# No state products in a head's first tile, no state update in its last, and no zeroed state

**Trace summary.** The page is one execution under the profiler, slowest core; times in us unless marked ns, Lnnn a source line. Parts: engine busy times, 40 slices in busy tenths (PEclk is TensorE's granted clock), DMA queues, the critical chain, the costliest instruction groups (busy, mean ns, idle before and its releaser), DMA issues.

```text
span 1131.2 us, 22860 instructions; the slowest of 8 cores (1111.5 to 1131.2 us)
## 1 busy us (share of the span) xinstructions
PE 978.7 (87%) x5445; PEld 639.1 (56%) x5445; DVE 590.1 (52%) x1414; ACT 586.5 (52%) x1122; POOL 576.7 (51%) x1437
## 2 busy tenths in 40 slices
PE   1385898998988889899999999889499999999997
PEld 1243676676666666677767666674144444444443
DVE  2643565757646656557657576533144444443333
ACT  4654567677666676666686776643122222222222
POOL 1206676777766777767777776713224444430000
PEclk9998899999989999989999999858799999999999
DMA  8502222223212122222231222105902222203443
GB/s 216 163 23 56 42 45 51 44 50 54 45 42 53 45 50 45 45 45 50 45 59 45 46 49 48 28 6 116 178 5 38 38 38 38 38 1 116 159 155 111
DMA packets 74718, 71.22 MB, mean 63 GB/s; under 512 B 39744, under 2 KB 56928, under 8 KB 74592
## 3 DMA queue, kind: packets, MB, share of 16 engines
q1 hardware_dynamic: 54032, 48.75, 15.3%
q0 software_dynamic: 20560, 21.01, 13.1%
HBM read 71.80 MB, written 18.94 MB: 80 GB/s over the span
## 4 chain that ended last, share of the span: by engine, by line
PE 48%; DMA 15%; DVE 12%; issue 11%; ACT 5%; SPq 4%; POOL 3%; DVEq 1%; ACTq 0%; POOLq 0%
PE p_pb L732 17%; PE p_pb L747 10%; PE p_pb L645 6%; PE p_pb L579 4%; DMA scr_x<-s_Xf 3%; PE p_pb L592 3%; DMA s_wbuf<-wsg 3%; DMA s_UVc<-scr_uv 3%; DMA scr_uv<-s_UVb 2%; SPq L386 2%; DVE s_td L1054 2%; DVE s_Xf L1010 2%; PE p_pb L605 2%; DVE s_Xf L1030 2%; DVE s_UV L1066 1%
## 5 line engine op out<-in xcount | busy, mean ns | idle before, releaser
L732 PE MATMUL p_pb<-s_hT,s_wbuf 128*128 128x512 bf16 x1024 | 225.2, 384 | 15.8 <-DMA s_wbuf<-wsg 15.8
L579 PE MATMUL p_pb<-s_hT,s_wbuf 128*128 128x512 bf16 x768 | 228.6, 395 | 0.5 <-DVE s_AQ L1033 0.5
L480 POOL TENSOR_TENSOR s_tw<-s_Xb,s_UVb 32x15 f32<-32x15 f32 (+7 forms) x480 | 141.2, 294 | 119.7 <-DMA s_Xb<-scr_x 67.1
L483 POOL TENSOR_TENSOR s_UVb<-s_UVb,s_tw 32x15 f32<-32x15 f32 (+7 forms) x480 | 144.8, 302 | 70.0 <-POOL s_tw L480 1.7
L732 PEld LDWEIGHTS p_pb<-s_hT,s_wbuf 128*128 128x128 bf16 x1024 | 101.1, 99 | 139.8 <-issue 21.7
L1066 DVE TENSOR_TENSOR s_UV<-s_UVc,s_diagm 128x512 fp32r<-128x512 f32 x64 | 68.8, 1114 | 121.6 <-DMA s_UVc<-scr_uv 120.9
L524 POOL TENSOR_TENSOR s_acc<-s_Bsb,s_acc 128x512 f32<-128x512 f32 x32 | 40.5, 1265 | 131.0 <-DVE s_xp L1130 131.0
L579 PEld LDWEIGHTS p_pb<-s_hT,s_wbuf 128*128 128x128 bf16 x768 | 63.4, 100 | 48.3 <-issue 10.0
L1119 DVE TENSOR_TENSOR s_xp<-p_pb,s_Csb 128x512 f32<-128x512 f32 x32 | 22.2, 693 | 124.5 <-PE p_pb L732 87.7
L1081 DVE TENSOR_TENSOR s_W<-s_W,p_pb 128x512 fp32r<-128x512 f32 x64 | 44.0, 687 | 53.1 <-PE p_pb L645 52.2
L605 PE MATMUL p_pb<-s_hT,s_wbuf 128*128 128x512 bf16 x256 | 70.4, 384 | 0.0
(11 more groups left out here) (160 smaller groups left out, 2278.7 us busy)
## 6 DMA issues: line engine op xcount, KB each, us to landing
s_wbuf<-wsg POOLq DMA_DIRECT2D x64, 256.0 KB, 4.7
s_xt<-x SPq DMA_DIRECT2D x16, 512.0 KB, 10.1
s_Grow<-scr_g SPq DMA_DIRECT2D x32, 256.0 KB, 3.4
scr_x<-s_Xf SPq DMA_DIRECT2D x32, 256.0 KB, 2.0
s_xr<-x SPq DMA_DIRECT2D x16, 512.0 KB, 4.3
y<-s_yt SPq DMA_DIRECT2D x16, 512.0 KB, 3.5
s_wo<-wout POOLq DMA_DIRECT2D x4, 1024.0 KB, 25.5
s_Xb<-scr_x SPq DMA_DIRECT2D x128, 8.0 KB
```

Of the source, the lines that this page charges most:

```text
L480: own.up(pool.tensor_tensor(out=tw[:, 0:i, i:16], in0=x[:, 0:i, i:i + 1].to_broadcast([32, i, 16 - i]), in1=u[:, i:i + 1, i:16].to_broadca ...
L483: own.up(pool.tensor_tensor(out=u[:, 0:i, i:16], in0=u[:, 0:i, i:16], in1=tw[:, 0:i, i:16], op=ALU.subtract))
L579: i = pe.matmul(bank(key)[:, :], lhsT=w[:, c, col[s]:col[s] + 128], rhs=hT[:, c, blk(tb)], start=(c == 0), stop=(c == 7))
L732: i = pe.matmul(bank(key)[:, :], lhsT=wbuf[n % 2][:, ch, col:col + 128], rhs=hT[:, ch, blk(tb)], start=(ch == 0), stop=(ch == 7))
```

**Starting point.**

| what | value |
|---|---|
| time, median of 3 runs (lowest to highest) | 1133.83 us (1126.59 to 1135.91) |
| time of the profiled execution | 1132.95 us |
| its span, slowest core (core 3) | 1131.2 us |
| spans of the eight cores | 1111.5 to 1131.2 us |
| PE busy, whole span | 978.7 us (87%) |
| PE busy, 130 to 770 us (head part) | 573.66 of 640 us |
| DVE, ACT, POOL busy, whole span | 590.1, 586.5, 576.7 us |
| PE waiting for POOL's zeroing (L460) on core 3, core 4 | 11.3 us, 3.5 us |
| granted clock of PE, mean, core 3, core 4 | 0.951, 0.961 |

**Reference program.**

```python
def step(S, inp):
    qd, w_c, u_c, a_c, ks, gl = inp
    v_new = u_c - jnp.einsum('bhck,bhkv->bhcv', w_c, S)
    o = jnp.einsum('bhck,bhkv->bhcv', qd, S) + jnp.einsum('bhij,bhjv->bhiv', a_c, v_new)
    S = S * jnp.exp(gl)[..., None, None] + jnp.einsum('bhck,bhcv->bhkv', ks, v_new)
    return S, o

S0 = jnp.zeros((Bsz, H, DK, DV), dtype=q.dtype)
_, o = lax.scan(step, S0, xs)        # S after the last chunk is not used
```

**Modification.** The state is zero before a head's first tile, so that tile makes neither the product `Wk` x `S` nor `S` x `qc`; its new state is a copy of the one product `Ks` x `yv`. A head's last tile makes neither that product nor the update of the state. GpSimd's zeroing and its semaphore `s0_ok` are gone, and the counts of bank 6 are adapted. Two waits of DVE that stood on bank 6 or on `S` are now on bank 7's last product.

```diff
 def chain_use(k, j, i):
-    return 5 + i, 4 * k + j
+    return 5 + i, 4 * k + j - i * (k // 4)
...
     def wait_state(h, k, j):
-        if k % 4 == 0 and j == 0:
-            h.wait_ge(s0_ok, k // 4 + 1)
-        elif j:
+        if j:
             wait_chain_read(h, k, j - 1, 1)
         else:
             wait_chain_read(h, k - 1, 3, 1)
...
-            def gram(n):
-                if n % 4 == 0:
-                    yield T * n + SCAN - 0.9
-                    if n:
-                        wait_chain_read(pool, n - 1, 3, 1)
-                    pool.memset(Sst[0][:].bitcast(F32), 0.0).then_inc(s0_ok, 1)
...
 # PE, scan(n), tile t = 4 * (n % 4) + j
-                    pe.matmul(PB[b][:, 0:128], lhsT=W[n % 2][:, j, :], rhs=Vs[:, n % 3, j, :], start=True, stop=False)
+                    i = pe.matmul(PB[b][:, 0:128], lhsT=W[n % 2][:, j, :], rhs=Vs[:, n % 3, j, :], start=True, stop=(t == 0))
                     yield at
                     if j == 0:
                         wait_read(pe, ("WK", n))
-                    wait_state(pe, n, j)
-                    pe.matmul(PB[b][:, 0:128], lhsT=Wk[:, j, :], rhs=s[:], start=False, stop=True).then_inc(full[b], 1)
+                    if t:
+                        wait_state(pe, n, j)
+                        i = pe.matmul(PB[b][:, 0:128], lhsT=Wk[:, j, :], rhs=s[:], start=False, stop=True)
+                    i.then_inc(full[b], 1)
                     yield at + 2.2
-                    b, _ = chain_use(n, j, 1)
                     wait_chain_read(pe, n, j, 0)
-                    wait_chain_free(pe, n, j, 1)
-                    pe.matmul(PB[b][:, 0:128], lhsT=Ks[r][:, j, :], rhs=yv[j % 2][:], start=True, stop=True).then_inc(full[b], 1)
+                    if t < NT - 1:
+                        b, _ = chain_use(n, j, 1)
+                        wait_chain_free(pe, n, j, 1)
+                        pe.matmul(PB[b][:, 0:128], lhsT=Ks[r][:, j, :], rhs=yv[j % 2][:], start=True, stop=True).then_inc(full[b], 1)
...
-                    pe.matmul(PB[7][:, tok(j)], lhsT=s[:], rhs=qc[n % 3][:, tok(j)], start=True, stop=False)
-                    i = pe.matmul(PB[7][:, tok(j)], lhsT=yv[j % 2][:], rhs=AQ[:, r, j, :], start=False, stop=True)
+                    if t:
+                        pe.matmul(PB[7][:, tok(j)], lhsT=s[:], rhs=qc[n % 3][:, tok(j)], start=True, stop=False)
+                    i = pe.matmul(PB[7][:, tok(j)], lhsT=yv[j % 2][:], rhs=AQ[:, r, j, :], start=(t == 0), stop=True)
...
 # DVE, before it writes Ks
                 if n >= 4:
-                    wait_chain_full(dve, n - 4, 3, 1)
+                    dve.wait_ge(full[7], n - 3)
...
 # DVE, scan(n)
-                    wait_state(dve, n, j)
-                    wait_chain_full(dve, n, j, 1)
-                    dve.scalar_tensor_tensor(out=Sst[(t + 1) % 2][:], in0=Sst[t % 2][:].bitcast(F32), scalar=egl[:, hd, t:t + 1],
-                                             in1=PB[b][:, 0:128], op0=ALU.mult, op1=ALU.add).then_inc(read[b], 1)
+                    if t == 0:
+                        if n:
+                            dve.wait_ge(full[7], n)
+                        wait_chain_full(dve, n, j, 1)
+                        dve.tensor_copy(out=Sst[1][:], in_=PB[b][:, 0:128]).then_inc(read[b], 1)
+                    elif t < NT - 1:
+                        wait_state(dve, n, j)
+                        wait_chain_full(dve, n, j, 1)
+                        dve.scalar_tensor_tensor(out=Sst[(t + 1) % 2][:], in0=Sst[t % 2][:].bitcast(F32),
+                                                 scalar=egl[:, hd, t:t + 1], in1=PB[b][:, 0:128], op0=ALU.mult,
+                                                 op1=ALU.add).then_inc(read[b], 1)
```

More of the change, by code:

```diff
@@ L277, in build_nc @@
     tail_ok, dg_ok = sem("tail_ok"), sem("dg_ok")
-    td_ok, dm_ok, ec_ok, qc_ok, nk_ok, pk_ok, sk_ok, xoff_ok, uvb_ok, uv_ok, s0_ok, o2_ok, q2_ok, rn_ok, mix_ok = (
-        sem(n) for n in ("td_ok", "dm_ok", "ec_ok", "qc_ok", "nk_ok", "pk_ok", "sk_ok", "xoff_ok", "uvb_ok", "uv_ok", "s0_ok",
+    td_ok, dm_ok, ec_ok, qc_ok, nk_ok, pk_ok, sk_ok, xoff_ok, uvb_ok, uv_ok, o2_ok, q2_ok, rn_ok, mix_ok = (
+        sem(n) for n in ("td_ok", "dm_ok", "ec_ok", "qc_ok", "nk_ok", "pk_ok", "sk_ok", "xoff_ok", "uvb_ok", "uv_ok",
                          "o2_ok", "q2_ok", "rn_ok", "mix_ok"))
@@ L504, in _ @@
                 pool.memset(xp[s][:, 0:3].bitcast(F32), 0.0).then_inc(tail_ok, 1)
-            play(*[f(n) for n in range(NU) for f in (heads, weights, gram, parts, decayed)])
+            play(*[f(n) for n in range(NU) for f in (heads, weights, parts, decayed)])
             pool.wait_ge(mix_ok, NU)
```

**After the run.** The edit hardly moved the run time (+0.38%).

The changed kernel takes 1137.26 us (median of 20 runs) against 1132.26 us of the kernel before (20 runs): ratio 1.0038, 95% interval 1.0021 to 1.0056. It is slower, by about 4 us. The profiled execution took 1130.51 us, the fastest of the 20, and its slowest core 1128.6 us. The medians are over all runs, while the ratios leave out the runs in which a die's cores ran at a lower granted clock and took longer.

The account below looks back on a forecast made before the run. A loop through several engines was taken as the bound: busy, in-order TensorE beside the diagonal blocks' round trip through DRAM and GpSimd's solve. Of 17 us removed, 9 to 10 absorbed, 7 won: 1133.8 - 7 = 1127 us, range 1118 to 1134.

Parts of the forecast that it names:

- what goes: At heads: TensorE's wait for GpSimd's late zeroing, 11.3 us over eight heads, and 24 products, 6 us, go.
- 7 of 17 us won: Over the eight heads: of 17 us removed, 9 to 10 us absorbed and 7 us won.
- 11.3 us of waits: TensorE's waits for GpSimd's zeroing at each head's first product with the state, 11.3 us over eight heads.
- 6 us of products: Three products of 128 columns per head, 0.25 us apart; 24 of them are 6 us.
- the waits for UV (11.6 us): TensorE's waits for UV beside GpSimd's solve, 11.6 us in all, not all at heads; an earlier TensorE only waits longer.
- The counter-case of the prediction: Idle time collects into one longer UV wait, clock falls in more heads, 2 us each: 1140 us; over 1% slower: 0.04.

**Why the prediction was wrong.**

The prediction was 1127 us, 7 us faster; the kernel became about 4 us slower (1137.26 against 1132.26 us, ratio 1.0038), outside the range of 1118 to 1134 us.

**The main cause of the measured loss is where PE's own program is fetched.** PE's program comes in by DMA in blocks of 16 KB, 256 instructions, one about every 17 to 18 us in the head part. With 64 instructions fewer on PE, two of these blocks moved into the transfers of 256 KB (`scr_x`) by which the diagonal blocks leave for DRAM, in units 20 and 28. These took 4.0 and 4.2 us as the mean of eight cores instead of 2.9 and 2.1 us, because the last of their 144 packets (nine of them in the one read above, in unit 28) started only as the block came to its end. The round trip behind them came late, PE starved, and its granted clock fell to 0.50: on six cores in unit 20 and on seven in unit 28. Up to the next issue of `scr_x` the two units took 5.5 us longer than before (22.8 and 23.3 us instead of 20.8 and 19.8 us), which is the whole loss and more. Two further kernels speak for the place and not the work. The kernel before with all its work, and 206 waits on a semaphore that long had its value at the start of PE's program, took 1.0108 times as long. The changed kernel with 90 such waits had no transfer of 3.8 us or more and took 1.0009 times the kernel before (0.9992 to 1.0026) instead of 1.0038 (1.0021 to 1.0056); the two intervals touch, so here the durations weigh more than the total. With 50 such waits the long transfers went to units 5 and 12, and the time stayed at 1.0041.

**Right: what goes.** GpSimd reached its zeroing late, PE waited for it 11.3 us on the slowest core, and all of that is gone. The 24 products are gone as well.

**The term that was mis-sized: 7 of 17 us won.** The prediction took 11.3 us of waits and 6 us of products, and let 9 to 10 us of them be absorbed by the chain of the solve (the round trip of the diagonal blocks) that runs beside PE. As far as the total shows, all of it was. PE's waits in the head part were 59.7 us before and 59.1 us after (mean of the cores): the 7.0 us for GpSimd turned into 3.5 us more for yv, 2.6 more for UV and 0.6 more for S. With the wait alone taken away, by letting each head's first tile read zeros that are made once, PE still waited 59.3 us and the time was 1.0029 times that of the kernel before, not less. The changed kernel with the 90 waits gives the sum of wait and products: a ratio of 1.0009, so no gain that could be measured. Its interval leaves room for a gain of 0.9 us, not for 7 us. The reasoning step that failed is counting the waits for UV (11.6 us) as the limit of what can be absorbed. They show where PE waited at the time; an earlier PE also waited longer at yv and S. The likely reason, read from the order of the program and not tested: ACT and DVE make these from PE's own products of just before, and with less other work in between, PE is back at them before they are ready.

**Not foreseen: a term outside the sum.** The counter-case of the prediction, given a chance of 0.04, was that idle time collects into the wait for UV, the granted clock falls more often, and the kernel takes 1140 us. In its form that is close to what came: the wait for UV grew from 8.9 to 11.5 us, and the time at a clock of 0.50 between units 2 and 31 from 17.5 to 24.3 us. But its cause is another. The changed kernel with the 90 waits has as long a wait for UV, 11.8 us, with 17.9 us at 0.50 and no loss. Units 20 and 28, those of the late transfers, hold 10.6 of the 24.3 us, against 1.7 us in the kernel before, which is more than the whole growth.

**What stays open.** With waits in the exact places of the removed instructions the changed kernel took 1.0129 times as long as the kernel before, and with zeros made once the kernel before took 1.0029 times as long. Both have far more time at a clock of 0.50 (43.1 and 32.9 us against 17.5 us), and only a part of it lies behind late transfers; why the clock fell there too is not known. That the change is worth nothing in itself rests on the one kernel with 90 waits against the kernel before as it stood. The partner meant for it, the kernel before with 105 such waits, had a long transfer of its own (unit 23, 4.1 us) and came out at 1.0034.

**What to carry to other kernels.**

In a long unrolled kernel whose critical path holds short transfers, adding or taking away a few dozen instructions on a busy engine moves the fetches of its program against these transfers. In this kernel waits that do no work moved the time by 0.3 to 1.1%. Before a change of under 1% is judged, time it at two or three shifts of the same program (met waits where the engine is idle), and look at the durations of the critical transfers unit by unit: a jump at the same unit on all cores is the sign. Compare the time at the lower clock as well: PE's waits can have the same sum in a kernel that is 1% slower. In this case removing 7.0 us of a wait left PE's waits at the same sum. So look at what PE would meet next, and for the chain that runs beside the wait, before it is counted as won.

**What the runs showed of the hardware.**

A transfer of 256 KB to DRAM takes 2.1 us undisturbed. What a 16 KB block of PE's program (q8) does to it depends sharply on when the block starts, measured from the issue of the transfer (all cores of all eight kernels, units 2 to 30):

| block after the issue by | transfers | mean duration |
|---|---|---|
| -2.5 to -1.0 us | 215 | 2.2 us |
| -1.0 to 0 us | 70 | 2.4 us |
| 0 to 0.5 us | 81 | 2.9 us |
| 0.5 to 0.75 us | 8 | 3.2 us |
| 0.75 to 1.25 us | 68 | 4.1 us |

After 1.25 us the durations are mixed, 2.1 to 4.7 us. In all 63 transfers of 3.8 us or more such a block started 0.96 to 2.17 us after the issue, and at least nine of the 144 packets started more than 1.75 us after it; in 29 of them no block of q14 was there. Of the transfers that met no block of q8 (from 1 us before the issue to the end), those that met one of q14 (8 KB) took 2.2 us on average, 61 of 640 of them 2.6 us or more and none 3.8 us; the 877 that met neither took at most 2.5 us.

A delay costs the kernel more than itself. Over all eight kernels and cores, units 3 to 29, the time from one issue to `scr_x` to the next, and the number of times that the granted clock fell in between, were:

| duration of the transfer | transfers | to the next issue | with a fall of the clock |
|---|---|---|---|
| under 2.2 us | 1284 | 20.2 us | 143 |
| 2.2 to 2.6 us | 184 | 20.3 us | 20 |
| 2.6 to 3.2 us | 168 | 20.9 us | 71 |
| 3.2 to 3.8 us | 29 | 21.9 us | 21 |
| 3.8 us or more | 63 | 23.4 us | 58 |

So a transfer that takes 2 us longer costs about 3 us, and the clock is part of that: behind the 58 with a fall the next issue came after 23.6 us, behind the 5 without one after 21.8 us.
